# Head pairs on the halves of TensorE's array in a hybrid attention layer

## What was changed

- Index key and index queries are laid on both 64-row halves of the partitions (the key twice, the queries of two heads above each other). The index products of two heads alternate between the row halves, and go to different banks. The first projection tile (`shared_tile(0)`) is cut in three and laid between them.
- The gate input is turned in blocks of 32 rows, and the eight gate products run in four row blocks, at one place and not at four; the gate weights lie four times in SBUF.
- Logits of two heads alternate between the row halves, half of the keys at a time. VectorE adds the mask by halves and merges the two maxima.
- The value product is turned: the values are stationary (64 columns), the probabilities move (128 columns), two heads alternate between the column halves. The result comes out transposed, so the gate, scaled by the softmax sum, is transposed on TensorE, and the three attention tiles of the mix are rounded and split as they come.
- The product of the own values moves into the state steps, and the order of ScalarE and VectorE in that stage is written anew.

```diff
@@ -429,15 +430,26 @@
                 pe.wait_ge(const_in, SMALL)
                 pe.wait_ge(a_kept, 4 * half + 4)
                 for i in range(4):
-                    last = nc.tensor.transpose(bank[2 + half][0:IGW, tiles(i)], a_tok[:, 4 * half + i, 0:IGW], ident)
-                last.then_inc(ikgT_made, 1)
+                    for hh in range(2):
+                        last = mm(bank[2 + half][IDIM * hh:IDIM * hh + IDIM, tiles(i)], a_tok[:, 4 * half + i, 0:IDIM], ident,
+                                  start=True, stop=True)
+                last.then_inc(ikT_made, 1)
 
             def turn_index_queries():
                 pe.wait_ge(iq_kept, 1)
                 pe.wait_ge(a_kept, 2)
-                for h in range(IH):
-                    last = nc.tensor.transpose(bank[1][0:IDIM, tiles(h)], iq_tok[:, h * IDIM:(h + 1) * IDIM], ident)
+                for g in range(IH // 2):
+                    last = nc.tensor.transpose(bank[1][:, tiles(g)], iq_tok[:, tiles(g)], ident)
                 last.then_inc(iqT_made, 1)
+
+            def turn_gates():
+
+                pe.wait_ge(ones_ready, 1)
+                pe.wait_ge(ik_split, 2)
+                for i in range(2):
+                    for r in range(T // 2):
+                        last = mm(bank[3][GB * r:GB * r + GB, tiles(i)], a_tok[:, 2 * r + i, IDIM:IDIM + GB], ident, start=True, stop=True)
+                last.then_inc(ggT_made, 1)
...
                         turn_index_queries()
-            turn_index_keys(1)
...
             def own_chunk(m):
@@ -482,7 +493,7 @@
                              hi[:, 0:OWN_W[b]], lo[:, 0:OWN_W[b]], k == 0, k == K - 1)
                 if b == PG_:
                     if k == 0:
-                        pe.wait_ge(dots_relu, IH)
+                        pe.wait_ge(z_kept, 3)
                     last = three(bank[4][:, 0:PW], hT_hi[:, k, tiles(HALO)], hT_lo[:, k, tiles(HALO)],
...
             def shared_tile(s, first=0, end=K):
 
                 t = s % T
+                if s == 0 and first == 0:
+                    pe.wait_ge(iq_kept, 1)
...
-            def gate_logits(r):
-
-                if r == 0:
-                    pe.wait_ge(dots_relu, IH)
-                    pe.wait_ge(ones_ready, 1)
-                    pe.wait_ge(gg_kept, 2)
-                if r >= 2:
-                    pe.wait_ge(z_kept, r - 1)
+            def gate_logits():
+
+                pe.wait_ge(dots_relu, IH + 1)
+                pe.wait_ge(gg_kept, 1)
                 for i in range(2):
-                    last = mm(bank[6 + r % 2][:, i * GKW:(i + 1) * GKW], ikgT[GP:GP + RANK + 1, tiles(2 * r + i)],
-                              wg[GP:GP + RANK + 1, :], start=True, stop=True)
-                last.then_inc(z_made, 1)
+                    for r in range(T // 2):
+                        rows = slice(GB * r, GB * r + RANK + 1)
+                        last = mm(bank[4 + (r + 2) % 4][:, i * GKW:(i + 1) * GKW], ggT[rows, i, :], wg[rows, :], start=True, stop=True)
+                        if i == 1:
+                            last.then_inc(z_made, 1)
...
+                pe.wait_ge(z_kept, 4)
...
-            def dots(h, half):
+            def dots(g, half):
 
                 pe.wait_ge(iq_split, 1)
                 pe.wait_ge(ik_split, half + 1)
-                if h >= 2:
-                    pe.wait_ge(dots_relu, h - 1)
+                if g:
+                    pe.wait_ge(dots_relu, 2 + half)
                 cols = slice(512 * half, 512 * half + 512)
-                last = three(bank[(6, 4)[h % 2] + half], iq_hi[0:IDIM, h, :], iq_lo[0:IDIM, h, :], ik_hi[0:IDIM, cols],
-                             ik_lo[0:IDIM, cols], True, True)
+                parts = ((iq_hi, ik_hi), (iq_hi, ik_lo), (iq_lo, ik_hi))
+                for i, (q, k) in enumerate(parts):
+                    for hh in range(2):
+                        rows = slice(IDIM * hh, IDIM * hh + IDIM)
+                        last = mm(bank[(6, 4)[hh] + half], q[rows, g, :], k[rows, cols], start=(i == 0), stop=(i == 2))
                 if half == 1:
                     last.then_inc(dots_made, 1)
 
 
-            for half in range(2):
-                dots(0, half)
-                dots(1, half)
-            for h in range(2, IH):
-                dots(h, 0)
-                dots(h, 1)
-            shared_tile(0)
+            shared_tile(0, 0, 3)
+            turn_index_keys(1)
+            dots(0, 0)
+            shared_tile(0, 3, 5)
+            dots(0, 1)
+            shared_tile(0, 5, K)
+            turn_gates()
+            dots(1, 0)
+            dots(1, 1)
             for s in range(SLOTS):
                 if s == 1:
                     shared_tile(s, 0, 2)
-                    pe.wait_ge(gg_kept, 2)
                     for m in range(OWN_FIRST[s] + 1):
                         own_chunk(m)
-                    gate_logits(0)
+                    gate_logits()
                     shared_tile(s, 2, K)
                 elif s > 1:
                     own_chunk(OWN_FIRST[s])
                     shared_tile(s)
                 if OWN_FIRST[s] + 2 < OWN_FIRST[s + 1]:
                     own_chunk(OWN_FIRST[s] + 2)
-                if 1 <= s < 4:
...
                 if s == 15:
                     own_products()
 
-            def logits(h):
-                p, rows = h // 2, slice(HD * (h % 2), HD * (h % 2) + HD)
-                if h == 0:
+            def logits(p, half):
+
+                n = 2 * p + half
+                if n == 0:
                     pe.wait_ge(att_kept, 1)
+                    pe.wait_ge(qT_split, 1)
+                    pe.wait_ge(kT_split, 1)
                 else:
-                    pe.wait_ge(logits_read, h)
-                pe.wait_ge(qT_split, 1)
-                pe.wait_ge(kT_split, 1)
+                    pe.wait_ge(logits_read, 2 * n)
                 if p:
                     pe.wait_ge(kT_rest, p)
-                for half in range(2):
-                    cols = slice(512 * half, 512 * half + 512)
-                    last = three(bank[6 + half], qT_hi[rows, p, :], qT_lo[rows, p, :], kT_hi[rows, p, cols], kT_lo[rows, p, cols],
-                                 True, True)
+                cols = slice(512 * half, 512 * half + 512)
+                parts = ((qT_hi, kT_hi), (qT_hi, kT_lo), (qT_lo, kT_hi))
+                for i, (q, k) in enumerate(parts):
+                    for hh in range(2):
+                        rows = slice(HD * hh, HD * hh + HD)
+                        last = mm(bank[6 + hh], q[rows, p, :], k[rows, p, cols], start=(i == 0), stop=(i == 2))
                 last.then_inc(logits_made, 1)
 
             def turn_prob(h, half):
@@ -674,22 +691,26 @@
                     if h == 0:
                         pe.wait_ge(mix_b, 1)
                     else:
-                        pe.wait_ge(probT_dve, h)
+                        pe.wait_ge(probT_act, h)
                 else:
-                    pe.wait_ge(probT_act, h + 1)
+                    pe.wait_ge(probT_dve, h + 1)
                 for i in range(4):
                     last = nc.tensor.transpose(bank[4][:, tiles(i)], prob[:, h % 2, tiles(4 * half + i)], ident)
                 last.then_inc(probT_made, 1)
 
-            def pv(h):
-                pe.wait_ge(probT_act, h + 1)
-                pe.wait_ge(probT_dve, h + 1)
-                if h:
-
-                    pe.wait_ge(mix_a, h)
+            def pv(p):
+
+                pe.wait_ge(gate_shared, p + 1)
+                if p:
+                    pe.wait_ge(mix_a, p)
+                nc.tensor.transpose(bank[5][:, tiles(PAIRS)], gate[:, tiles(p)], ident)
+                pe.wait_ge(probT_act, 2 * p + 2)
+                pe.wait_ge(probT_dve, 2 * p + 2)
                 for kt in range(T):
-                    last = mm(bank[5][:, h * HD:(h + 1) * HD], probT[:, h % 2, kt, :], v_tok[:, kt, h * HD:(h + 1) * HD],
-                              start=(kt == 0), stop=(kt == T - 1))
+                    for hh in range(2):
+                        h = 2 * p + hh
+                        last = mm(bank[5][HD * hh:HD * hh + HD, tiles(p)], v_tok[:, kt, h * HD:(h + 1) * HD], probT[:, hh, kt, :],
+                                  start=(kt == 0), stop=(kt == T - 1))
                 last.then_inc(pv_made, 1)
 
...
-            for j in range(HEADS + 2):
-                if j == 0:
-                    before_own(0)
-                if j < HEADS:
-                    logits(j)
-                if 1 <= j <= HEADS:
-                    turn_prob(j - 1, 0)
-                if 0 < 2 * j < STEPS:
-                    before_own(2 * j)
-                if 1 <= j <= HEADS:
-                    turn_prob(j - 1, 1)
-                if j >= 2:
-                    pv(j - 2)
-                if 2 * j < STEPS:
-                    before_own(2 * j + 1)
+            def value_of_own():
+
+                pe.wait_ge(logits_read, 4 * PAIRS)
+                for p in range(2):
```

(234 more changed lines are left out.)

88 lines of the change are left out of this document (24 added, 64 removed).

## The program it belongs to

```
h = rms_norm(x, norm_g);  proj = h @ w_in        # columns: aq ak av az iq ik iw pu pz gq gk gv gg gz
# A: sparse attention, 6 heads x 64; an indexer of 4 heads x 64 (one shared key) picks the keys
score = sum_h iw[h] * relu(iq[h] . ik);  keep the 256 largest causal keys of each query
A = softmax(q k^T over kept keys) @ v * silu(az)
# B: pooling mixer, 4 groups x 64, windows 2/4/8/16, linear map per group, * silu(pz)
# C: gated linear attention, 4 heads, dk 48, dv 96
glog = log_sigmoid(gg @ w_gate + b_gate) / 16    # gg has rank 16
state = exp(glog) * state + k v^T;  o = q state;  C = rms_norm(o) * silu(gz)
```

## Where the time went without the edit

| | |
|---|---|
| time before, median of 2 runs | 247.16 us (240.93 to 253.4) |
| the profiled execution, its own time | 233.37 us |
| its span | 231.7 us |
| PE (TensorE matmul) busy | 221.2 us, 95% |
| PEld (weight load, overlaps PE) | 195.6 us, 84% |
| VectorE (DVE) | 176.4 us, 76% |
| ScalarE (ACT) | 124.0 us, 54% |
| GpSimd (POOL) | 165.3 us, 71% |
| DMA | 31.18 MB, mean 135 GB/s |

### One profiled run, no edit

How to read it: one execution, slowest core, us unless ns; L and a number is a source line. 1 busy time by engine, 2 the same in 40 slices (tenths; PEclk the granted TensorE clock), 3 DMA queues, 4 the chain that set the end, 5 groups by cost and what they waited for, 6 DMA issues and landing times.

```text
span 231.7 us, 3753 instructions; the slowest of 8 cores (228.6 to 231.7 us)
## 1 busy us (share of the span) xinstructions
PE 221.2 (95%) x1323; PEld 195.6 (84%) x1323; DVE 176.4 (76%) x327; ACT 124.0 (54%) x229; POOL 165.3 (71%) x152
## 2 busy tenths in 40 slices
PE   7989999998799999999999999999899899999994
PEld 5878888996599989999998999898679788999772
DVE  2299997488889999999999999984789876651122
ACT  5484493066644587753646457758774644532200
POOL 0388609999597789989969469758999999960010
PEclk9999999999869999999999999999999999999999
DMA  5899695224435336423263522464769992020002
GB/s 127 226 328 249 149 264 194 71 66 115 100 86 128 97 79 174 108 62 90 96 122 108 175 84 64 117 116 149 222 219 269 333 298 114 0 93 0 0 0 91
DMA packets 17187, 31.18 MB, mean 135 GB/s; under 512 B 2433, under 2 KB 9618, under 8 KB 16914
## 3 DMA queue, kind: packets, MB, share of 16 engines
q1 hardware_dynamic: 17026, 30.95, 47.3%
q10 hardware_dynamic: 144, 0.00, 0.0%
HBM read 30.43 MB, written 0.52 MB: 134 GB/s over the span
## 4 chain that ended last, share of the span: by engine, by line
PE 53%; DMA 14%; POOL 13%; issue 7%; DVE 6%; ACT 4%; SPq 2%; DVEq 0%; ACTq 0%; POOLq 0%
PE ps L407 13%; PE ps L409 12%; PE ps L408 11%; POOL own_lo L1312 4%; DMA xu_raw<-in_x 4%; DMA raw<-in_w_g 3%; PE ps L712 3%; DMA x_raw<-in_xT 3%; POOL wg_lo L1306 3%; POOL wg_hi L1305 3%; PE ps L691 3%; PE ps L755 2%; DVE sq_sum L1070 2%; DMA raw<-in_w_gv 2%; DVE xu_lo L1194 2%
## 5 line engine op out<-in xcount | busy, mean ns | idle before, releaser
L1312 POOL TENSOR_TENSOR own_lo<-raw,own_hi 128x384 fp32r<-128x384 f32 (+2 forms) x40 | 50.7, 1279 | 20.1 <-ACT own_hi L849 19.7
L1126 DVE TENSOR_SCALAR_CACHE_REDUCE relus<-scores,cand 128x1024 uint8<-128x1024 f32 x32 | 40.6, 1270 | 0.0
L849 ACT ACTIVATE own_hi<-raw 128x384 fp32r<-128x384 f32 (+2 forms) x40 | 22.9, 578 | 23.5 <-PE ps L409 13.4
L407 PE MATMUL ps<-wa_hi,hT_hi 128*128 128x468 f32 x64 | 24.8, 388 | 0.9 <-DVE hT_lo L1063 0.9
L1194 DVE SCALAR_TENSOR_TENSOR xu_lo<-xu_raw,rstd,xu_hi 128x512 fp32r<-128x512 f32 x14 | 19.8, 1421 | 7.3 <-ACT xu_hi L901 7.3
L408 PE MATMUL ps<-wa_lo,hT_hi 128*128 128x468 f32 x64 | 24.3, 379 | 0.0
L409 PE MATMUL ps<-wa_hi,hT_lo 128*128 128x468 f32 x64 | 23.9, 374 | 0.0
L407 PE MATMUL ps<-wg_hi,hT_hi 128*128 128x288 f32 x64 | 20.1, 314 | 0.3
L1414 POOL TENSOR_TENSOR wo_lo<-wo_raw,wo_hi 128x1024 fp32r<-128x1024 f32 x8 | 19.7, 2468 | 0.7
L712 PE MATMUL ps<-kd,xu_hi 128*128 128x384 f32 x56 | 18.1, 378 | 2.2 <-DVE xu_lo L1194 1.1
L409 PE MATMUL ps<-wg_hi,hT_lo 128*128 128x288 f32 x64 | 19.6, 307 | 0.0
(11 more groups left out here) (239 smaller groups left out, 637.9 us busy)
## 6 DMA issues: line engine op xcount, KB each, us to landing
raw<-in_w_own SPq DMA_DIRECT2D x16, 256.0 KB, 2.9
wo_raw<-in_w_out SPq DMA_DIRECT2D x8, 512.0 KB, 6.9
x_raw<-in_xT SPq DMA_DIRECT2D x14, 256.0 KB, 5.9
xu_raw<-in_x SPq DMA_DIRECT2D x14, 256.0 KB, 6.0
raw<-in_w_a SPq DMA_DIRECT2D x8, 234.0 KB, 5.3
raw<-in_w_own SPq DMA_DIRECT2D x8, 224.0 KB, 2.6
raw<-in_w_own SPq DMA_DIRECT2D x8, 192.0 KB, 2.8
raw<-in_w_gv SPq DMA_DIRECT2D x8, 192.0 KB, 2.5
```

Source lines behind the costliest of these rows:

```text
L407: mm(out, a_hi, b_hi, start=start, stop=False, **more)
L849: run(own_hi[m % RING][:, 0:own_width(m)], raw[:, i % RAW, 0:own_width(m)], ACT.Copy).then_inc(own_rounded, 1)
L1126: link(vec.tensor_scalar(out=seen[:, 0:S], in0=scores[:, :], scalar1=threshold, scalar2=None, op0=op, op1=ALU.add, accum_out=cnt[:, :]))
L1312: gp.tensor_tensor(own_lo[m % RING][:, 0:width], raw[:, own_at(m) % RAW, 0:width], own_hi[m % RING][:, 0:width].bitcast(F32), ALU.subtract ...
```

## A guess before measuring

TensorE, busy 95% of the span, was taken as the bound. Savings on index, clock, logits, value and gate products, less 0.8 us for key turns, summed to about 16.5 us; 4.5 given back, net minus 12 from 233.4: 222 us, range 213 to 236.

## Measured

Run time went up by 5.1%.

The kernel became slower: the ratio to before is 1.051, 95% interval 1.046 to 1.057. The medians of all runs are 247.8 us after (11 runs) and 240.4 us before (10 runs). The profiled execution took 244.99 us after, with a span of 243.3 us, against 233.37 and 231.7 us before.

A forecast was written before the change was run, and what follows sets the result against it.

The forecast's parts named there:

- What leaves TensorE should mostly leave the time, as long as those two keep up.: Wherever the change acts: TensorE bounds the kernel, so its savings mostly shorten the time if VectorE and DMA engines keep up.
- Index products: Index stage: 24 products of 512 columns, one every 0.23 us, become 12 slots, minus 2.8 us.
- Gate products: Gate logits: eight products become two slots, minus 2 us with the new turns.
- Logits: Attention stage: 36 products become 18 slots, minus 4.2 us.
- Value products: Attention stage: 11.4 us for six heads becomes 5.6 us with the extra turns, put at minus 5.5 us.
- halves of the array overlap: Pooling products: eight of 128 columns take 1.07 us, five slots not eight, so overlap of array halves is real.
- I expect it not to fall: Index products: the clock, granted at 0.50 after 61.5 us, stays up with tile products laid between, minus 3 us.
- I give back 4.5 us.: State input, masks and exponentials have less TensorE work to hide behind, and GpSimd's weight splitting runs close: plus 4.5 us.
- The strongest way to the other side: Halves don't overlap, logits save nothing, TensorE stands about 2 us at each of three pairs: 239 us; slower given 5%.

The follow-up runs named there:

- the attention half: Only the attention-stage part of the change (logits by head pairs and key halves, turned value products, mix split as it comes) applied to the kernel before: 241.3 us.
- The early part: Only the part ahead of the attention stage (index products, first tile between them, gate products in row blocks) applied to the kernel before: 231.9 us.

## Looking back

### Why the prediction was wrong

The prediction was 222 us, range 213 to 236, with 81% for faster. The kernel became 5.1% slower.

- **Main cause.** The attention stage ran 9.2 us longer (54.1 against 44.9 us) though TensorE's work in it fell by 9.6 us (2.1 us of it only moved behind the stage), because TensorE then stood for VectorE and ScalarE (14.2 against 1.1 us), and ran an estimated 5.7 us longer for the halved clock. What made the chain through VectorE that long is mostly that VectorE's operations were held beside GpSimd, which splits the output weights at that time. With only the attention part of the change, the loss was 10.7 us; with GpSimd's subtraction left out of that kernel and of the one before, it was 2.6 us. VectorE's busy time in the stage fell from 42.3 to 31.3 us with it, 7.1 us of that in the subtraction for the low part of the state input (20.2 to 13.1 us), for which TensorE waited most. The kernel before had the same held operation (17.3 us, 12.8 without GpSimd's subtraction), but enough TensorE work beside it: leaving GpSimd's subtraction out gained it 0.4 us.
- **How VectorE waits.** The new kernel also merges two maxima of a pair on VectorE and changes the sign, in operations on 2 columns. In the timeline of after, VectorE first, then GpSimd:

```profile
192.41 2.09 DVE L1291 TENSOR_TENSOR nmx<-mx 128x2 f32<-128x2 f32 x1
194.54 0.98 DVE L1293 TENSOR_SCALAR nmx<-nmx 128x2 f32<-128x2 f32 x1
195.43 0.74 DVE L1247 SCALAR_TENSOR_TENSOR xu_lo<-xu_raw,rstd,xu_hi 128x512 fp32r<-128x512 f32 x1
```
```profile
192.14 2.34 POOL L1512 TENSOR_TENSOR wo_lo<-wo_raw,wo_hi 128x1024 fp32r<-128x1024 f32 x1
194.45 1.04 POOL L1511 TENSOR_SCALAR wo_hi<-wo_raw 128x1024 fp32r<-128x1024 f32 x1
195.58 2.81 POOL L1512 TENSOR_TENSOR wo_lo<-wo_raw,wo_hi 128x1024 fp32r<-128x1024 f32 x1
```

  The merge (192.41) ends at 194.50 us, with GpSimd's subtraction (194.48); the sign change ends at 195.52 us, with GpSimd's next operation (195.49). Once GpSimd had finished, the same two took 0.16 and 0.17 us. The one-column negation of the kernel before took 0.15 to 0.16 us all six times, beside the same GpSimd work. The Trainium skill, "SBUF — State Buffer", section Who interferes with whom, says that VectorE and GpSimd share one pair of SBUF ports by an exclusive lock, and that a VectorE operation with two SBUF inputs contends with a GpSimd operation that reads SBUF. The trace agrees for the merge, which has two such inputs: 2.09 us against 0.16 us. The merge is the smaller part of the loss: with both maxima merged in one operation of one column a head, the attention half took 239.4 us, against 241.3 us.
- **"What leaves TensorE should mostly leave the time, as long as those two keep up."** This step failed. TensorE was busy for 95% of the span, but in the middle of the stage VectorE was busy for 14.5 of 17 us, part of it held beside GpSimd, and the DMA engines at a share of 0.95. The prediction wrote these numbers down and then took them for room: about 7.5 us of the stage's products were saved, and 18.8 us of standing and half clock came in their place.
- **The sizes of the products.** Right for all but one. Index products: a pair of 512-column products every 0.23 us. Gate products: 0.93 us for eight, where two of them took 0.91 us. Logits: a pair of products in the time of one, as forecast. Value products: too large a saving. It was put at 5.5 us (its own terms, 11.4 and 5.6 us, give 5.8). From start to start a head took 1.71 us before and a pair takes 2.1 us with the gate turned, which makes 10.3 us before, 6.3 us after, and 4 us saved. The 9.6 us by which TensorE's work in the stage fell look like the forecast for logits and value products together (4.2 and 5.5 us) only because 2.1 us of value products moved behind the stage. That halves of the array overlap was read rightly from the pooling products before.
- **The clock.** "I expect it not to fall" held at the index products (1.00, where it had been 0.50). But it fell 7 us later, at 68.5 us, 2 us after TensorE had stood for 1.3 us, and stayed halved through the wait of 6.3 us until 78.6 us. TensorE was busy at half clock for 3.9 us there, where it had been for 6.8 us before (61.4 to 68.2 us), so about 1.5 us came back of the 3 us forecast, by estimate. In the attention stage it fell three times, and about 5.7 us were lost there.
- **"I give back 4.5 us."** This term was mis-sized. The attention stage gave back 18.8 us (13.1 us of standing, 5.7 us of half clock). The early part gave back all it had won: with it alone the kernel took 231.9 us against 230.6 us. In the new kernel TensorE came to the own weights 6.2 us earlier and then waited for them 8.6 us in the whole span. ScalarE's rounding of these weights, moved behind the relus, cost 2.0 us: with it put back where it was, the early part alone took 229.9 us.
- **The strongest way to the other side** named idle time at each pair, 2 us each, and products that don't overlap. The idle time was real and longer (14.2 us in the stage), but the overlap was there too, so it had only half of the mechanism.
- **What stays open.** In the attention stage without GpSimd's subtraction TensorE still stood for 7.1 us more than in the kernel before. The order of the pairs is a possible reason, not shown: the two heads of a pair fill both probability buffers, and the first turned probabilities start at 176.06 us, where they started at 168.82 us. Two other orders of the attention stage, one with the state steps spread and one with a second pair of probability buffers, took 248.8 and 249.7 us against 241.3 us; they changed several engines at once and did not show it. Whether a good order exists wasn't settled.

### What to carry to other kernels

Packing two products into one slot of TensorE pays only what the next engine leaves. Before counting it, list the operations of the other engines that lie between two TensorE steps, and see which of them stand in the way of a neighbour engine. Keep small VectorE operations on such a chain to one column with a scalar operand (0.15 to 0.21 us here, against 0.16 to 2.1 us), and away from GpSimd's long operations. An operation that is held in both kernels can cost nothing in one and microseconds in the other, once TensorE has too little work beside it. And count the clock: in this stage 13.1 us more of standing went with about 5.7 us lost at half clock.

### What the runs showed of the hardware

- A VectorE operation on 128x2 elements took up to 2.09 us, thirteen times its 0.16 us, beside a GpSimd subtraction; the mask operation that reads one operand from PSUM and one from SBUF took 0.68 us each time, with or without GpSimd.
- The subtraction for the low part of the state input (128x512, two tensors in SBUF) took 0.74 us once GpSimd had finished and up to 2.92 us beside its subtractions.
- It is not only GpSimd's reading that holds VectorE. In after, the two-column sign change at 171.98 us ended at 173.88 us, with GpSimd's memset (173.85 us), and the two subtractions queued behind it ended at the same time:

```profile
171.98 1.90 DVE L1293 TENSOR_SCALAR nmx<-nmx 128x2 f32<-128x2 f32 x1
172.06 1.82 DVE L1247 SCALAR_TENSOR_TENSOR xu_lo<-xu_raw,rstd,xu_hi 128x512 fp32r<-128x512 f32 x2
```
```profile
172.05 1.80 POOL L1501 MEMSET ut<- 128x2048 f32 x1
```

  On cores 3 to 7 the sign change took 1.9 us there and the memset 1.80 us; on cores 0 to 2 it took 0.17 us and the memset 1.84 us. It started 0.07 us ahead of the memset on all of them; what decides which engine waits is not shown.

- Taking an operation out moved the wait to the next one: the scaled gate grew from 0.66 to 1.18 us on the mean when the merge shrank.
- Four row blocks of 17 rows each ran eight fp32 products of 192 columns in 0.93 us, where four groups of two had taken 0.9 us each.
